# Two transformer blocks on one core: another order of the modulation units, of the weight splits and of the steps in the mixers

**Profiler page.** One profiled execution on the slowest core, in us unless ns is written; L12 is line 12 of the kernel. 1 busy time (PEld: TensorE's weight loads), 2 busy tenths in 40 slices (PEclk: granted clock), 3 DMA queues, 4 the chain that ended last, 5 costly groups with the idle time before them and its releaser, 6 DMA issues.

```text
span 1799.2 us, 26861 instructions
## 1 busy us (share of the span) xinstructions
PE 1647.6 (92%) x10914; PEld 1420.9 (79%) x10914; DVE 1190.9 (66%) x1662; ACT 536.0 (30%) x1062; POOL 375.8 (21%) x308
## 2 busy tenths in 40 slices
PE   7978599999899999999888999999999798889996
PEld 6867489999688999988645578888888475679996
DVE  6653478888866888859764464444444687478886
ACT  4424231111353122143465340101011545641111
POOL 1100124444112444400000111212122000134442
PEclk9989899999999999999999999999999899999998
DMA  7850655565656555542201313233333140235551
GB/s 292 296 202 11 235 188 177 187 187 177 235 186 222 176 176 178 180 168 94 82 1 33 132 59 105 90 97 93 98 92 102 37 151 24 70 93 177 176 175 46
DMA packets 69875, 247.27 MB, mean 137 GB/s; under 512 B 7456, under 2 KB 10528, under 8 KB 69664
## 3 DMA queue, kind: packets, MB, share of 16 engines
q1 hardware_dynamic: 69792, 246.18, 42.5%
HBM read 245.10 MB, written 1.05 MB: 137 GB/s over the span
## 4 chain that ended last, share of the span: by engine, by line
PE 64%; DVE 26%; ACT 8%; issue 2%; DMA 1%; SPq 0%; DVEq 0%; ACTq 0%
PE psum L352 14%; PE psum L354 14%; PE psum L353 14%; DVE lo_ring L317 8%; DVE relu L1158 4%; DVE hid_lo L1159 3%; PE psum L368 3%; PE psum L370 2%; PE psum L369 2%; PE psum L988 2%; DVE x L1121 1%; PE psum L451 1%; DVE normed L1119 1%; DVE c_soft L1807 1%; ACT c_p L1628 1%
## 5 line engine op out<-in xcount | busy, mean ns | idle before, releaser
L1965 POOL TENSOR_SCALAR hi_ring<-raw_ring 128x1024 fp32r<-128x1024 f32 x304 | 375.6, 1238 | 1396.5 <-PE psum L354 935.5
L317 DVE TENSOR_TENSOR lo_ring<-raw_ring,hi_ring 128x1024 fp32r<-128x1024 f32 x356 | 535.5, 1505 | 76.1 <-PE psum L354 30.9
L352 PE MATMUL psum<-x_hi,hi_ring 128*128 128x256 f32 (+1 forms) x1360 | 427.7, 315 | 24.9 <-DVE lo_ring L317 13.0
L353 PE MATMUL psum<-x_lo,hi_ring 128*128 128x256 f32 (+1 forms) x1360 | 422.2, 310 | 0.0
L354 PE MATMUL psum<-x_hi,lo_ring 128*128 128x256 f32 (+1 forms) x1360 | 422.1, 310 | 0.0
L352 PE MATMUL psum<-hid_hi,hi_ring 128*128 128x256 f32 (+1 forms) x1024 | 316.8, 309 | 4.1 <-DVE hid_lo L1159 4.1
L354 PE MATMUL psum<-hid_hi,lo_ring 128*128 128x256 f32 (+1 forms) x1024 | 314.6, 307 | 0.0
L353 PE MATMUL psum<-hid_lo,hi_ring 128*128 128x256 f32 (+1 forms) x1024 | 314.0, 307 | 0.0
L352 PEld LDWEIGHTS psum<-x_hi,hi_ring 128*128 128x128 f32 x1360 | 261.2, 192 | 48.8 <-DVE lo_ring L317 18.2
L353 PEld LDWEIGHTS psum<-x_lo,hi_ring 128*128 128x128 f32 x1360 | 261.4, 192 | 13.4 <-issue 0.2
L354 PEld LDWEIGHTS psum<-x_hi,lo_ring 128*128 128x128 f32 x1360 | 261.3, 192 | 13.1
(11 more groups left out here) (376 smaller groups left out, 1962.5 us busy)
## 6 DMA issues: line engine op xcount, KB each, us to landing
raw_ring<-weights SPq DMA_DIRECT2D x460, 512.0 KB, 3.9
h_const<-hyb_consts SPq DMA_DIRECT2D x1, 1088.0 KB, 11.7
x<-xT SPq DMA_DIRECT2D x1, 1024.0 KB, 5.9
x<-ctxT SPq DMA_DIRECT2D x1, 1024.0 KB, 17.1
outT<-x SPq DMA_DIRECT2D x1, 1024.0 KB, 4.8
shared<-shared_consts SPq DMA_DIRECT2D x1, 398.0 KB, 13.8
par<-params SPq DMA_DIRECT2D x1, 301.5 KB, 6.5
```

What stands on the lines that cost most here:

```text
L317: nc.vector.tensor_tensor(lo_ring[:, s, :], raw_ring[:, UNIT_AT[u] % RAW_SLOTS, :], hi_ring[:, s, :].bitcast(F32), ALU.subtract).then_inc( ...
L352: nc.tensor.matmul(bank(u % BANKS, T), w_hi, hi[:, k, 0:T], start=(k == 0), stop=False)
L353: nc.tensor.matmul(bank(u % BANKS, T), w_hi, lo[:, k, 0:T], start=False, stop=False)
L1965: nc.gpsimd.tensor_scalar(hi_ring[:, n % SPLIT_SLOTS, :], raw_ring[:, slot, :], 1.0, 0.0, ALU.mult, ALU.add).then_inc(hi_ready, 1)
```

**Timings so far.**

- device time, median of 3 runs: 1801.04 us (1799.09 to 1804.51)
- the profiled execution: its time, its span: 1801.04 us, 1799.2 us
- TensorE (PE) busy: 1647.6 us, 92%
- VectorE (DVE) busy: 1190.9 us, 66%
- ScalarE (ACT) busy: 536.0 us, 30%
- GpSimd (POOL) busy: 375.8 us, 21%
- mean granted TensorE clock: 0.976
- chain that ended last: PE 64%, DVE 26%, ACT 8%, issue 2%, DMA 1%
- first mixer, 30 to 60 us: PE, DVE, POOL busy: 30.00, 27.63, 0.00 us
- recurrent mixer's second half, 497 to 556 us: PE, DVE, ACT busy: 54.88, 40.37, 26.18 us

**Reference program.**

```
# first block: DEPTH = 2 layers, D = 1024, SEQ = 256; x (1, 256, 1024)
for layer in range(2):
    mix = hybrid_mixer(x, ...) if layer % 2 == 0 else recurrent_mixer(x, ...)
    x = layer_norm(DN_ALPHA * x + mix, ln1_g[layer], ln1_b[layer])
    x = layer_norm(DN_ALPHA * x + sqrelu_mlp(x, mlp_w1[layer], mlp_w2[layer]), ln2_g[layer], ln2_b[layer])

def hybrid_mixer(x, ...):
    proj = x @ w_in
    qa, ka, va, qkv_b, z, beta_logit, a_logit = split_cols(proj, HYB_SPLITS)
    o_a = sliding_window_attention(...)
    qkv_b = jax.nn.silu(causal_dwconv(qkv_b, conv_w))
    beta = jax.nn.sigmoid(beta_logit)
    g = -jnp.exp(a_log) * jax.nn.softplus(a_logit + dt_bias)
    o_b = gated_delta_rule(qb, kb, vb, g, beta)
    ...
    return jnp.concatenate([o_a, o_b], axis=-1) @ w_out

def recurrent_mixer(x, w_in, conv_w, conv_b, w_a, b_a, w_x, b_x, lam, w_out):
    xr, gate = split_cols(x @ w_in, (LRU_WIDTH, LRU_WIDTH))
    xr = causal_dwconv(xr, conv_w, conv_b)
    h = rg_lru(xr, w_a, b_a, w_x, b_x, lam)      # a first-order scan over time
    return (h * jax.nn.gelu(gate)) @ w_out

# second block, twice: its norms are scaled and shifted by
def modulation(cvec, w_mod, b_mod):
    m = jax.nn.silu(cvec) @ w_mod + b_mod
    return jnp.split(m[:, None, :], N_MOD, axis=-1)
# then mixer (latent attention, two convolutions) and an MLP with relu squared, D_FF = 4096
```

**Modification.** The modulation units of the three layer norms go from 2 + 5 to 2 + 2 and stand ahead of the next stage's first units in the stream instead of behind three of them; six units form a new place "gates" ahead of the native gate projections, and `pre_mix` and `post_mix` get 8 units each instead of 7 and 6. The batches change with it (their third ends in "gates", where ScalarE copies `mod_rows`). The hi splits of units 4 to 13 of the first mixer go from ScalarE to GpSimd. The logits matmuls go ahead of unit 0 of the first mixer, with what hangs on them one unit earlier. In the recurrent mixer the three lo splits of the output weights stand behind the scans instead of between them, and the hi and lo splits of the products stand each one block behind the Gelu or product of the same loop, instead of at the blocks listed in `GATED_SPLITS` and `GATED_LOS`. The first three lo splits of the second block's first MLP stand between two norms.

```diff
--- before.py
+++ after.py
@@ -60,15 +60,15 @@
 REC_MODS = {j: 3 if j == 2 else 1 for j in range(REC_FIRST - 1, KT)}
 _FIRST_MIXER = [(1 if part == 0 else (f"in{u}", HYB_MODS.get(u, 0))) for u in range(HYB_IN) for part in range(2)]
 _CHAIN = [("v_tok", 2), ("gram", 2), ("qk", 0), ("AT", 6), ("o_sums", 6), ("scores0", 5), ("probs0", 1), ("scores1", 5), ("probs1", 1)]
-_NORM = lambda n: [LEAD, (f"mean{n}", 2), (f"norm{n}", 5)]
-_REC = []
+_NORM = lambda n: [(f"mean{n}", 2), (f"norm{n}", 2)]
+_REC = [REC_FIRST - 1]
 for _j, _n in REC_MODS.items():
-    _REC += [(f"rec{_j}", _n)] + [1] * (_j < KT - 1)
+    _REC += [1, (f"rec{_j}", _n)]
 for _j in range(GATES):
     _REC += [1, (f"gate{_j}", 1)]
-_STREAM = _FIRST_MIXER + _CHAIN + [KT] + _NORM(0) + [MLP_UNITS - LEAD] + _NORM(1) + _REC + [KT, KT] + _NORM(2)
+_STREAM = _FIRST_MIXER + _CHAIN + [KT] + _NORM(0) + [MLP_UNITS] + _NORM(1) + _REC + [("gates", 6), KT, KT] + _NORM(2)
 L2_UNITS = L2_IN + 3 + KT + MLP_UNITS
-_STREAM += [MLP_UNITS - LEAD, ("mean3", 2), EARLY, ("pre_mix", 7), L2_UNITS - EARLY - MLP_UNITS + LEAD, ("post_mix", 6), MLP_UNITS - LEAD, L2_UNITS]
+_STREAM += [MLP_UNITS, ("mean3", 2), EARLY, ("pre_mix", 8), L2_UNITS - EARLY - MLP_UNITS, ("post_mix", 8), MLP_UNITS, L2_UNITS]
 
 
 UNIT_AT, MOD_AT, STREAM, MOD_RANGE = [], [], [], {}
@@ -91,15 +91,16 @@
 U_ROUT = U_RGELU + KT
 U_MLP2 = U_ROUT + KT
 U_L2 = U_MLP2 + MLP_UNITS
-AFTER_MODS = {u + i for u in (U_HOUT, U_ROUT) for i in range(LEAD)} | {U_L2 + LEAD}
+U_MLP3 = U_L2 + L2_UNITS - MLP_UNITS
+AFTER_MODS = {u + i for u in (U_HOUT, U_ROUT, U_MLP3) for i in range(LEAD)} | {U_L2 + LEAD}
 UNITS = len(UNIT_AT)
 NATIVE = range(U_RGELU, U_RGELU + KT)
 SPLIT_UNITS = [u for u in range(UNITS) if u not in NATIVE]
 SPLIT = {u: n for n, u in enumerate(SPLIT_UNITS)}
-ACT_HI = list(range(SPLIT_SLOTS, 14)) + [L + u for L in (U_L2, U_L2 + L2_UNITS) for u in range(SPLIT_SLOTS, L2_IN + 3 + KT)]
+ACT_HI = [L + u for L in (U_L2, U_L2 + L2_UNITS) for u in range(SPLIT_SLOTS, L2_IN + 3 + KT)]
 LAST_SPLIT = len(SPLIT_UNITS)
 assert len(MOD_AT) == MOD_UNITS
-BATCHES = [14, 10, 14, 7, 3]
+BATCHES = [14, 10, 13, 7, 4]
 BATCH_AT = [sum(BATCHES[:b]) for b in range(len(BATCHES) + 1)]
 WIDE = max(BATCHES)
 COND_AT = 2 * (WIDE - 1)
@@ -502,20 +503,19 @@
 
     def hyb_pe(pe):
         pe.wait_ge(x_loaded, 16)
+        pe.wait_ge(par_loaded, 16)
+
+        for t in range(2):
+            for k in range(KT):
+                last = nc.tensor.matmul(psum[:, 4, 8 * t:8 * t + 8], x[:, k, t * P:(t + 1) * P], pcol("tail", 8 * k, 8),
+                                        start=(k == 0), stop=(k == KT - 1))
+        last.then_inc(flag("logits"), 1)
         for u in range(HYB_IN):
             unit(pe, u, x_hi, x_lo, SEQ, first=(lambda k: pe.wait_ge(x_ready, k + 1)) if u == 0 else None)
-            if u == 1:
-
-                pe.wait_ge(par_loaded, 16)
-                for t in range(2):
-                    for k in range(KT):
-                        last = nc.tensor.matmul(psum[:, 4, 8 * t:8 * t + 8], x[:, k, t * P:(t + 1) * P], pcol("tail", 8 * k, 8),
-                                                start=(k == 0), stop=(k == KT - 1))
-                last.then_inc(flag("logits"), 1)
             if u == min(HYB_MODS):
                 pe.wait_ge(flag("cond_set"), 1)
             mods(pe, f"in{u}")
-            if u == 6:
+            if u == 5:
 
                 pe.wait_ge(hyb_loaded, 16)
                 pe.wait_ge(flag("log_decay"), 1)
@@ -707,8 +707,7 @@
             else:
                 other_set()
                 nc.scalar.activation(h_z[:, u - 18, :], bank(u % BANKS, SEQ), ACT.Silu).then_inc(drained[u % BANKS], 1)
-            next_hi_act(act, u)
-            if u == 2:
+            if u == 1:
                 act.wait_ge(flag("abs_ready"), 1)
                 exp_set()
                 nc.scalar.activation(row(EXP_ABS), row(ABS), ACT.Exp).then_inc(flag("exp_abs"), 1)
@@ -791,6 +790,10 @@
             lo_split(dve, u)
         dve.wait_ge(par_loaded, 16)
 
+        dve.wait_ge(flag("logits"), 1)
+        link(nc.vector.tensor_copy(h_lg[:, :, :].rearrange("p t c -> p (t c)"), psum[:, 4, 0:16]))
+        link(nc.vector.tensor_tensor(row2(A_IN), h_lg[:, :, 4:8], bc(pcol("dt_bias", 0, 4), 2), ALU.add))
+        nc.vector.scalar_tensor_tensor(row(ABS), row(A_IN), -1.0, row(A_IN), ALU.mult, ALU.min).then_inc(flag("abs_ready"), 1)
 
         def conv(i):
             wait_drained(dve, i)
@@ -826,14 +829,9 @@
             else:
                 wait_unit(dve, u - 1)
             next_lo(dve, u)
-            if u == 1:
-                dve.wait_ge(flag("logits"), 1)
-                link(nc.vector.tensor_copy(h_lg[:, :, :].rearrange("p t c -> p (t c)"), psum[:, 4, 0:16]))
-                link(nc.vector.tensor_tensor(row2(A_IN), h_lg[:, :, 4:8], bc(pcol("dt_bias", 0, 4), 2), ALU.add))
-                nc.vector.scalar_tensor_tensor(row(ABS), row(A_IN), -1.0, row(A_IN), ALU.mult, ALU.min).then_inc(flag("abs_ready"), 1)
-            if u == 3:
+            if u == 2:
                 log_decay()
-            if u == 7:
+            if u == 6:
                 dve.wait_ge(flag("cumsum"), 1)
                 link(nc.vector.tensor_copy(row(G), psum[:, 4, 16:24]))
                 for p in range(PAIRS):
@@ -1209,6 +1207,7 @@
                         last = nc.tensor.matmul(o, w_lo, r_hi[:, 2 * b + k, :], start=False, stop=(k == 1))
             last.then_inc(unit_done, 1)
             mods(pe, f"gate{b}")
+        mods(pe, "gates")
         for u in range(U_RGELU, U_RGELU + KT):
             native(pe, u, SEQ)
         first_units(pe, U_ROUT, x_hi, x_lo, SEQ, lambda k: pe.wait_ge(x_ready, KT * (s + 2) + k + 1))
@@ -1220,8 +1219,6 @@
             pe.wait_ge(flag("ctx_squares"), k + 1)
             last = nc.tensor.matmul(bank(6, SEQ), ones[:, :], ctx_sq[:, k, CONTEXT], start=(k == 0), stop=(k == KT - 1))
         last.then_inc(flag("ctx_sum"), 1)
-
-    GATED_SPLITS = {5: (0, 1), 6: (2, 3), 7: (4, 5, 6, 7)}
 
     def rec_act(act, link, s):
         act.wait_ge(flag("abs_ready"), 2)
@@ -1256,6 +1253,7 @@
                 other_set()
                 nc.scalar.activation(r_s[:, k, :], r_t[:, k, :], ACT.Tanh, scale=r_lam[:, 5, k:k + 1]).then_inc(flag("r_tanh"), 1)
         act.wait_ge(flag("r_tanh"), KT)
+        next_mods_act(act, "gates")
         for k in range(KT):
             exp_set()
             nc.scalar.activation(r_t[:, k, :], r_t[:, k, :], ACT.Exp, scale=r_lam[:, 4, k:k + 1]).then_inc(flag("r_decay"), 1)
@@ -1268,11 +1266,9 @@
             wait_unit(act, u)
             other_set()
             nc.scalar.activation(r_gate[:, k, :], bank(u % BANKS, SEQ), ACT.Gelu_apprx_tanh).then_inc(drained[u % BANKS], 1)
-            for j in GATED_SPLITS.get(k, ()):
-                split_act(act, s + 1, j, SEQ, r_q)
-
-    SCAN_LOS = [3, 5, 7]
-    GATED_LOS = {3: (0,), 4: (1,), 5: (2,), 6: (3,), 7: (4, 5, 6, 7)}
+            if k:
+                split_act(act, s + 1, k - 1, SEQ, r_q)
+        split_act(act, s + 1, KT - 1, SEQ, r_q)
 
     def rec_dve(dve, link, s):
         nc.vector.memset(r_pad[:, :, 0:B_TAPS - 1], 0.0).then_inc(flag("pads_set"), 1)
@@ -1317,13 +1313,13 @@
             link(nc.vector.scalar_tensor_tensor(r_s[:, k, :], r_t[:, k, :], 1.0, r_s[:, k, :], ALU.add, ALU.mult))
             link(nc.vector.tensor_tensor(r_s[:, k, :], r_s[:, k, :], r_i[:, k, :], ALU.mult))
             link(nc.vector.tensor_tensor_scan(r_q[:, k, :], r_t[:, k, :], r_s[:, k, :], 0.0, ALU.mult, ALU.add))
-            if k in SCAN_LOS:
-                lo_split(dve, U_ROUT + SCAN_LOS.index(k))
+        first_los(dve, U_ROUT)
         for k in range(KT):
             wait_drained(dve, U_RGELU + k)
             nc.vector.tensor_tensor(r_q[:, k, :], r_q[:, k, :], r_gate[:, k, :], ALU.mult).then_inc(flag("normed_f32"), 1)
-            for j in GATED_LOS.get(k, ()):
-                split_dve(dve, s + 1, j, SEQ, r_q)
+            if k:
+                split_dve(dve, s + 1, k - 1, SEQ, r_q)
+        split_dve(dve, s + 1, KT - 1, SEQ, r_q)
         for k in range(KT):
             u = U_ROUT + k
             wait_unit(dve, u)
@@ -2018,6 +2014,8 @@
                 modulated_dve(dve, L.norm, TB if L.l else SEQ, L.split)
                 l2_dve(dve, link, L)
                 gated_dve(dve, link, L.norm + 1, L.T, L.l, 2)
+                if L.l == 0:
+                    first_los(dve, U_MLP3)
                 modulated_dve(dve, L.norm + 2, L.T, L.split + 2)
                 dve.wait_ge(x_ready, KT * (L.split + 4))
                 link(nc.vector.memset(y[:, :, 0:L.T], 0.0))
```

**Predicted.** The prediction took the recurrent mixer as where the end moves, with TensorE and VectorE balanced there before. It summed 1801 + 9.6 (recurrent mixer) + 1 (first mixer) + 1 (norms) = 1812.6, say 1812.5 us, range 1804 to 1820.

**Outcome.** Slower: a run takes 0.95% more time than it did.

| | before | changed |
|---|---|---|
| median of the 5 runs first compared | 1804.5 us | 1819.2 us (1815.0 to 1821.8) |
| ratio, with 95% interval | | 1.0095 [1.0072, 1.0119] |
| median of all 22 runs of that comparison | | 1821.8 us (1812.1 to 1827.4) |
| ratio of a later repeat on one chip with the last two experiments | | 1.0110 [1.0089, 1.0131] |

What follows compares the result with a forecast made beforehand.

Steps and rivals of the forecast that it cites:

- the held-up Gelus: recurrent mixer: Gelu 2 waits behind the first hi split, native unit 6 waits for it; about +9.6 us.
- the losses beside GpSimd: first mixer: ten hi splits moved to GpSimd slow VectorE, and part of that surfaces, about +4 us.
- a gain of 3 us for the logits in the first mixer: first mixer: the logits, 3.47 us of TensorE, move into idle time at the start, about -3 us.
- +1 us for the norms and what stands around them: norms: nine modulation units leave, one joins pre_mix, three lo splits stand ahead of one norm; +1 us in all.
- The six modulation units ahead of the native projections: recurrent mixer: they cost TensorE 2.80 us, so native unit 5 ends near 535.2 us.
- the copy of their sums: recurrent mixer: the mod_rows copy starts the scans about 1 us later, first gated block near 541.4 us.
- The first mixer: +1 forecast: first mixer: net of about -3 us for the logits and about +4 us for the GpSimd splits.
- 7 us for VectorE: first mixer: VectorE pays some 0.7 us for each of ten hi splits on GpSimd, about 7 us.
- the three lo splits that stand behind this update: norms: three lo splits now stand ahead of one norm, counted within the +1 us for the norms.

Runs made afterwards that it cites:

- the last two experiments: the changed kernel with ScalarE's recurrent-mixer loop and the first mixer's hi splits put back, ratio 1.0040; the same with three MLP units also put back, 0.9999.

**Why the prediction was too low: the held-up Gelus were seen, the losses beside GpSimd were not all counted.**

The change made the kernel slower, as forecast, by about 17 us (ratio 1.0095) where 11.5 us was forecast. The median of five runs, 1819.2 us, was just inside the range that ended at 1820 us; the median of all 22 runs, 1821.8 us, was above it. The forecast, 1812.5 us, was added to 1801 us, the median of three runs of the kernel before; its median over five runs was 1804.5 us and over 31 later ones 1805.0 us, so 3.5 to 4 us of the miss lie there. The rest lies in two terms: a gain of 3 us for the logits in the first mixer that was not kept, and +1 us for the norms and what stands around them, where GpSimd's splits beside VectorE cost 3 us.

The stretches named here run between TensorE instructions that both kernels have. The first mixer ends with the rotation matmuls, at 93.07 us before. The recurrent mixer's stretch goes from the sums that begin layer norm 1 to those that begin layer norm 2, and the last one from the sums of squares at post_mix to those behind the second block's first MLP.

**The main cause was seen and sized well.** It was said that ScalarE's first hi split of the product would stand between Gelu 1 and Gelu 2, wait there for VectorE's scans, and leave TensorE without a free bank after six of eight native gate projections, for 9.6 us. In the changed kernel TensorE stood idle 7.49 us after 96 of 128 native matmuls, the rest ran slower, at a granted clock of 0.79 (9.03 us for what takes 7.17 us at the head of an unbroken row), and the recurrent mixer's stretch took 127.05 us instead of 118.37, and 128.81 us when the kernel was profiled again. With only the recurrent mixer's order changed in the kernel before, the gap was 8.41 us; with only ScalarE's loop put back in the changed kernel the native projections ran in one piece of 27.89 us and the stretch took 119.69 us. The order of ScalarE's in-order queue is the cause: nothing was computed more, and VectorE's new order stayed in that last kernel.

**One step on the way was wrong and did no harm.** The six modulation units ahead of the native projections were counted with 2.8 us, which only shortened the gap in the forecast's sum, and the copy of their sums with 1 us, which went into it. With the modulation units' places alone changed the stretch took 118.22 us, against 118.37 us before. Half of what they add, 1.4 us, is no longer spent in the norm ahead (three units fewer at 0.47 us); the native units began 0.7 us later, and the wait ahead of the output projection was 1.05 us instead of 1.93.

**The first mixer: +1 forecast, +4.2 measured.** Here a step failed: the logits' 3 us of gain were set against the GpSimd splits' loss, as if TensorE kept what it gains at the start. With the logits alone moved in the kernel before, TensorE began the sixth unit (unit 5) 3.4 us earlier, at 31.92 instead of 35.33 us, although the logits took 6.97 us there for the 3.47 us that they take later. Two units on nothing was left. The log_decay block, one unit earlier on VectorE and 3.6 us long, made TensorE wait 1.96 us for a lo part, its granted clock was 0.78 from 40 to 45 us, and unit 7 began at 43.03 us against 42.84. The rotation matmuls came at 92.94 us instead of 93.07. The loss beside GpSimd was near the 4 us forecast: the hi splits on GpSimd alone put the rotation matmuls 3.8 us later, with VectorE 4.9 us busier between 18 and 70 us. That was luck in part, as the forecast had 7 us for VectorE and gave no reason why 4 of them should reach TensorE. The Trainium skill, page "SBUF — State Buffer", section "SBUF: two separate sides", describes the pair of ports that VectorE and GpSimd share as an exclusive lock. By that rule the trace agrees: a 0.35 us convolution step took 1.15 us beside a GpSimd split, and the split took 1.93 us where it takes 1.04 us alone.

**The norms and their surroundings: +1 forecast, +3 measured.** The forecast asked how many modulation units stand in each norm, and not when the weights behind them arrive. In the stream the second block's first MLP units now come behind eight modulation units. So GpSimd splits them during VectorE's gated update, which took 15.3 us instead of 12.2 us. With the modulation units' places alone changed, the stretch with this update took 383.39 us against 380.17 us. It is the same contention that the forecast had priced in the first mixer, at a place where it was not looked for. The forecast did charge the three lo splits that stand behind this update; they fell into 3.26 us in which VectorE had been idle, and put off the next norm by 0.4 us at most.

**The sum.** The three places give 8.7 + 4.2 + 2.9 = 15.8 us in the first profile of the changed kernel and 10.4 + 3.9 + 3.1 = 17.4 us in its repeat, for 17 to 20 us of the whole. On one chip, the changed kernel stood at 1.0110, with ScalarE's loop and the first mixer's hi splits put back at 1.0040, and with the three MLP units also put back ahead of their modulation units at 0.9999 [0.9985, 1.0012]. The four parts of the change, each alone in the kernel before, add up to 0.0101.

**What stays open** is the size of each part in the whole time. In the changed kernel ScalarE's loop alone gave back 4 us where its stretch shrank by 7.4, and the first mixer's hi splits alone gave back nothing where their stretch shrank by 3.8; together they gave 12.6 us by the ratios (14.6 by the medians) for 11.2 us of their stretches, and the third part 7.4 us (5.4) for 2.6 us of its own stretch. Each of these times is known to about 5 us, so the runs are too few to tell such differences from chance. The mean granted clock goes with the times: 0.963 over the runs of the changed kernel, 0.967 with two parts back, 0.970 with three and before. In the two profiles of kernels with the first mixer's splits on GpSimd and the mixer ending at 97 us (the changed kernel, and that part alone), the untouched attention stretch took 6 us more at a lower clock, but in two others that end there too, the changed kernel profiled again and the one with ScalarE's loop put back, it took 149.0 and 149.7 us, against 150.7 us before. So a lower clock may hold some us of the outcome, and no run here shows which wait brings it about.

**What to carry to other kernels.**

Before a step is put between two others on an in-order engine, look at what the step waits for and at who waits for the steps behind it: here an 0.4 us copy held up Gelus whose only task for TensorE was to free a bank, and it cost more than any other part of the change. When an order of loads changes, follow each weight to the engine that unpacks it and ask what the neighbour on VectorE or GpSimd is doing at that time; a contended instruction was stretched here by 0.5 to 0.9 us, which is at most the length of GpSimd's split (1.04 us). What one engine gains at the start lasts only to its next wait for another: here 3.4 us of gain were gone two units later, because a block of VectorE had moved up with the work.

**What was not expected of the hardware.**

TensorE's clock differs from run to run of one kernel: the 22 runs of the changed kernel lie between 1812.1 us at a mean granted clock of 0.970 and 1827.4 us at 0.962, and the kernel before has 1796.8 us at 0.975 and 1812.7 us at 0.965. That is almost as much as the effect that was looked for, and a single pair of profiles gave 26 us for what is 17 us. The Trainium skill, page "TensorE: Matmul & The Clock Gate", section "What's actually happening", says that the moment at which the clock changes is not tied to the kernel's start; the traces here agree: with the first mixer ending at 97.29 and 97.00 us, the same part of the attention had a granted clock of 0.57 in one profile of the changed kernel (199.2 to 222.6 us) and of 0.84 in its repeat (194.2 to 214.2 us).

A gap also costs more than its length: after 7.3 to 8.4 us without work the next 32 native matmuls took 9.03 to 10.06 us in four profiles, where 32 of them take 7.17 us at the head of an unbroken row.
